# Two-part matmuls of 512 columns in the up slabs of the expert layer, with the sum of the halves on VectorE

**Profiler page.** One profiled execution on the slowest core, in us unless ns is written; L12 is line 12 of the kernel. 1 busy time (PEld: TensorE's weight loads), 2 busy tenths in 40 slices (PEclk: granted clock), 3 DMA queues, 4 the chain that ended last, 5 costly groups with the idle time before them and its releaser, 6 DMA issues.

```text
span 1674.8 us, 34396 instructions
## 1 busy us (share of the span) xinstructions
PE 1657.1 (99%) x10855; PEld 1499.6 (90%) x10855; DVE 1309.1 (78%) x2404; ACT 1024.4 (61%) x1620; POOL 135.5 (8%) x121
## 2 busy tenths in 40 slices
PE   8999999999999999999999999999999999999998
PEld 7999899999999999988888888999888888888886
DVE  7867865899877777777777777899777778978776
ACT  7757555767556666655454554765566557766555
POOL 0035200444000000000000000210000000000000
PEclk9999999999999999999999999999999999999999
DMA  6543464777755555477777877542455554346553
GB/s 214 174 151 104 150 226 143 234 228 226 236 189 173 175 175 177 153 249 241 241 248 252 254 246 243 194 152 88 151 166 196 190 189 155 102 162 197 190 191 113
DMA packets 113614, 315.65 MB, mean 188 GB/s; under 512 B 12832, under 2 KB 44832, under 8 KB 113296
## 3 DMA queue, kind: packets, MB, share of 16 engines
q1 hardware_dynamic: 112032, 310.43, 57.4%
q0 software_dynamic: 1200, 4.07, 0.8%
q10 hardware_dynamic: 320, 0.34, 0.1%
HBM read 296.43 MB, written 18.35 MB: 188 GB/s over the span
## 4 chain that ended last, share of the span: by engine, by line
PE 94%; DVE 3%; ACT 2%; issue 1%; DMA 0%; ACTq 0%; DVEq 0%
PE bank L273 12%; PE bank L274 12%; PE bank L275 12%; PE bank L342 11%; PE bank L343 11%; PE bank L344 11%; PE bank L294 9%; PE bank L298 4%; PE bank L1591 3%; PE bank L2085 2%; PE bank L334 1%; PE bank L336 1%; PE bank L335 1%; DVE wlo L245 1%; PE bank L1287 1%
## 5 line engine op out<-in xcount | busy, mean ns | idle before, releaser
L245 DVE TENSOR_TENSOR wlo<-raw,whi 128x1024 fp32r<-128x1024 f32 x499 | 615.4, 1235 | 120.0 <-ACT whi L237 114.0
L237 ACT ACTIVATE whi<-raw 128x1024 fp32r<-128x1024 f32 x524 | 550.5, 1052 | 19.4 <-PE bank L336 11.4
L273 PE MATMUL bank<-x,whi 128*128 128x256 f32 (+3 forms) x1712 | 499.7, 292 | 0.7 <-DVE x L723 0.3
L275 PE MATMUL bank<-x,wlo 128*128 128x256 f32 (+3 forms) x1712 | 484.2, 283 | 0.0
L274 PE MATMUL bank<-x,whi 128*128 128x256 f32 (+3 forms) x1712 | 483.9, 283 | 0.0
L273 PEld LDWEIGHTS bank<-x,whi 128*128 128x128 f32 x1712 | 326.2, 191 | 3.9 <-issue 1.8
L274 PEld LDWEIGHTS bank<-x,whi 128*128 128x128 f32 x1712 | 326.8, 191 | 0.3
L275 PEld LDWEIGHTS bank<-x,wlo 128*128 128x128 f32 x1712 | 326.1, 190 | 0.0
L342 PE MATMUL bank<-whi,yhi 128*128 128x512 f32 x816 | 319.4, 391 | 1.2 <-DVE ylo L2433 1.1
L343 PE MATMUL bank<-wlo,yhi 128*128 128x512 f32 x816 | 318.1, 390 | 0.0
L344 PE MATMUL bank<-whi,ylo 128*128 128x512 f32 x816 | 317.6, 389 | 0.0
(11 more groups left out here) (354 smaller groups left out, 1777.0 us busy)
## 6 DMA issues: line engine op xcount, KB each, us to landing
raw<-in_stream SPq DMA_DIRECT2D x524, 512.0 KB, 3.6
act_spill<-h SPq DMA_DIRECT2D x124, 128.0 KB, 3.3
h<-act_spill SPq DMA_DIRECT2D x124, 128.0 KB, 3.7
h<-in_x SPq DMA_DIRECT2D x2, 512.0 KB, 5.0
arena<-in_keys POOLq DMA_DIRECT2D x1, 1024.0 KB, 5.9
h_spill<-h SPq DMA_DIRECT2D x1, 1024.0 KB, 6.2
arena<-h_spill POOLq DMA_DIRECT2D x8, 128.0 KB, 3.7
arena<-in_g_final POOLq DMA_DIRECT2D x4, 128.0 KB, 3.7
```

The lines of the kernel that those rows point to most:

```text
L237: nc.scalar.activation(whi[:, q * 1024:(q + 1) * 1024], raw[:, q * 1024:(q + 1) * 1024], ACT.Copy).then_inc(hi_ready, 1)
L245: nc.vector.tensor_tensor(wlo[:, q * 1024:(q + 1) * 1024], raw[:, q * 1024:(q + 1) * 1024], whi[:, q * 1024:(q + 1) * 1024].bitcast(F32), ...
L273: nc.tensor.matmul(bank[b][:, 0:T], whi[:, w], xhi[:, x], start=k == 0, stop=False)
L275: last = nc.tensor.matmul(bank[b][:, 0:T], wlo[:, w], xhi[:, x], start=False, stop=k == KT - 1)
```

**Old kernel.**

| what | value |
|---|---|
| profiled execution, its own time | 1676.54 us |
| its span in the trace | 1674.8 us |
| granted TensorE clock, mean | 0.998 |
| busy: TensorE, VectorE, ScalarE, GpSimd | 99%, 78%, 61%, 8% |
| chain that ended last, by engine | TensorE 94%, VectorE 3%, ScalarE 2%, issue 1% |
| wait of TensorE for the first `ylo` of L2433 (output projection after the expert layer) | 1.1 us, once |
| wait of TensorE for L2190 at the first wide slab (L334) | 0.6 us, once |
| split by VectorE (L245), mean of one | 1.235 us |
| split by GpSimd (L253), mean of one, 290 to 655 us | 2.424 us, 24 of them |
| VectorE busy in 410 to 450 us (searches) | 38.57 of 40 us |

**Computes.**

```python
def peer_ffn(n, w_q, sub_keys, expert_u, expert_v):
    ...
    v_half, i_half = lax.top_k(s, PEER_TOPK)            # s: token x 8 heads x 2 sides x 128 keys
    cand = v_half[:, :, 0, :, None] + v_half[:, :, 1, None, :]
    best, pos = lax.top_k(cand..., PEER_TOPK)
    ...
    u = expert_u[eb]
    act = gelu(einsum('td,tkd->tk', xb, u), approximate=False) * gb
    return einsum('tk,tkd->td', act, expert_v[eb])
```

**Patch.** All up slabs up to number 126 go from `up` to `up_halves`, which the later layers already use: each of eight `whi` tiles is multiplied with xhi and xlo side by side (512 columns, into the two halves of the bank), and each of eight `wlo` tiles with xhi (256 columns, added to the second half). The two halves are then summed outside TensorE: ScalarE copies the second half into HR (`half_out`), VectorE adds the first (`half_sum`, which frees the bank), and ScalarE applies gelu in place (`half_gelu`, one slab behind). GpSimd may take three of four splits in the searches where it took one of two. The spills wait on the gelu's own semaphore. Apart from that, `up_wide` takes its four banks in the order in which they come free, and `y(0)` of the output projection comes ahead of `split(15)` on VectorE. H0 is 0.

```diff
@@ -322,18 +322,18 @@
             pe.wait_ge(lo_ready, n0 + k + 1)
-            for tt in range(TT):
+            for b in sorted(range(4), key=lambda b: banks_out[b] if banks_out else b):
+                tt, nh = b // 2, b % 2
                 x = slice(k * SEQ + tt * P, k * SEQ + (tt + 1) * P)
-                for nh in range(2):
-                    if bank_free is not None:
-                        pe.wait_ge(bank_free, 2 * tt + nh + 1)
-                    if banks_out is not None:
-                        pe.wait_ge(up_evac, banks_out[2 * tt + nh])
-                    o = bank[2 * tt + nh][:, :]
-                    w = slice(q * 1024 + nh * 512, q * 1024 + (nh + 1) * 512)
-                    nc.tensor.matmul(o, xhi[:, x], whi[:, w], start=k == 0, stop=False)
-                    nc.tensor.matmul(o, xhi[:, x], wlo[:, w], start=False, stop=False)
-                    last = nc.tensor.matmul(o, xlo[:, x], whi[:, w], start=False, stop=k == KT - 1)
+                if bank_free is not None:
+                    pe.wait_ge(bank_free, b + 1)
+                if banks_out is not None:
+                    pe.wait_ge(up_evac, banks_out[b])
+                o = bank[b][:, :]
+                w = slice(q * 1024 + nh * 512, q * 1024 + (nh + 1) * 512)
+                nc.tensor.matmul(o, xhi[:, x], whi[:, w], start=k == 0, stop=False)
+                nc.tensor.matmul(o, xhi[:, x], wlo[:, w], start=False, stop=False)
+                last = nc.tensor.matmul(o, xlo[:, x], whi[:, w], start=False, stop=k == KT - 1)
             last.then_inc(slabs_done, 1)
@@ -1511,12 +1512,12 @@
             for k in range(E1):
-                if k % 2 == 0:
+                if k % 4 != 3:
                     beside = 0.0
                     if k + 1 < 58 and sum(u[0] for u in wide[w:]) > 2.8:
                         by_pool.add(k + 1)
                         beside = 2.6
-                spent = max(spent, 2.85 * (k - 1)) + (0.0 if k in by_pool else 1.25)
+                spent = max(spent, 2.85 * (k - 1)) + (0.0 if k in by_pool else 1.25) + (0.45 if k > H0 else 0.0)
                 taken.append([])
@@ -1564,8 +1565,14 @@
             pe.wait_ge(s("scores_in"), 6)
-            up(pe, N_U, U_U, 0, 0, 4, SEQ, x_ready=lo_base(T_WQ, 1))
-            steps(pe, COLS_AT - 1, 4, lambda i, r: up(pe, N_U + 1, U_U + 1, i, r, 4, SEQ))
+            if H0:
+                up(pe, N_U, U_U, 0, 0, 4, SEQ, x_ready=lo_base(T_WQ, 1))
+            else:
+                up_halves(pe, N_U, U_U, 0, 0, 4, x_ready=lo_base(T_WQ, 1))
+            if H0:
+                steps(pe, H0 - 1, 4, lambda i, r: up(pe, N_U + 1, U_U + 1, i, r, 4, SEQ))
+            k1 = max(H0, 1)
+            steps(pe, COLS_AT - k1, 4, lambda i, r: up_halves(pe, N_U + k1, U_U + k1, i, r, 4))
@@ -1593,7 +1600,7 @@
             def step(i, r):
-                up(pe, N_U + E1, U_U + E1, i, r, 4, SEQ, between=lambda: pair(i, r, 0))
+                up_halves(pe, N_U + E1, U_U + E1, i, r, 4, between=lambda: pair(i, r, 0))
                 pair(i, r, 1)
@@ -1634,25 +1641,47 @@
+            def half_out(k0, i, r):
+                q = (k0 + r) % 4
+                act.wait_ge(slabs_done, at(N_U + k0, i, r, 4) + 1 + RING)
+                act.wait_ge(spill_sem(q), rounds(k0, i, r, 4) * 16 + 16)
+                nc.scalar.activation(HR[:, q * SEQ:(q + 1) * SEQ], bank[(U_U + k0 + r) % 2][:, SEQ:2 * SEQ], ACT.Copy)\
+                    .then_inc(s("u_half"), 1)
+            def half_gelu(k0, i, r):
+                q = slice((k0 + r) % 4 * SEQ, ((k0 + r) % 4 + 1) * SEQ)
+                act.wait_ge(up_evac, at(U_U + k0, i, r, 4) + 1 + 2)
+                nc.scalar.activation(HR[:, q], HR[:, q], ACT.Gelu).then_inc(s("u_act"), 1)
             def step1(i, r):
                 split_hi(act, N_U + AHEAD, i, r, 4)
                 gelu(N_U, U_U, i, r)
-            steps(act, E1 - 12, 4, step1)
-            for k in range(E1 - 12, COLS_AT):
+            def step_halves(k):
+                split_hi(act, N_U + k + AHEAD, 0, 0, 4)
+                half_out(k, 0, 0)
+                if k > H0:
+                    half_gelu(k - 1, 0, 0)
+            steps(act, min(H0, E1 - 12), 4, step1)
+            for k in range(min(H0, E1 - 12), COLS_AT):
                 if k == E1 - 10:
                     act.wait_ge(s("gate_x"), 1)
                     nc.scalar.activation(GATE, GATE, ACT.Exp).then_inc(s("gate_e"), 1)
                     act.wait_ge(s("lb_x"), 2)
                     nc.scalar.activation(LBE, LBE, ACT.Exp).then_inc(s("lb_e"), 1)
-                split_hi(act, N_U + k + AHEAD, 0, 0, 4)
-                gelu(N_U + k, U_U + k, 0, 0)
+                if k < H0:
+                    split_hi(act, N_U + k + AHEAD, 0, 0, 4)
+                    gelu(N_U + k, U_U + k, 0, 0)
+                else:
+                    step_halves(k)
             act.wait_ge(s("cols_tr"), 1)
             act.wait_ge(s("h_spilled"), 16)
             nc.scalar.activation(GT_COLS, bank[5][:, 0:SEQ], ACT.Copy).then_inc(s("gate_cols"), 1)
             for k in range(COLS_AT, E1):
-                split_hi(act, N_U + k + AHEAD, 0, 0, 4)
-                gelu(N_U + k, U_U + k, 0, 0)
+                step_halves(k)
             act.wait_ge(s("cols"), 1)
@@ -1664,16 +1693,20 @@
             split_hi(act, N_U + E1 + AHEAD, 0, 0, 4)
-            gelu(N_U + E1, U_U + E1, 0, 0)
+            half_out(E1, 0, 0)
+            half_gelu(E1 - 1, 0, 0)
             def step2(i, r):
                 split_hi(act, N_U + E1 + 1 + AHEAD, i, r, 4)
                 g_out(i, r)
-                gelu(N_U + E1 + 1, U_U + E1 + 1, i, r)
+                half_out(E1 + 1, i, r)
+                half_gelu(E1, i, r)
             steps(act, SCAT - 1, 4, step2)
             g_out(0, SCAT - 1)
+            half_gelu(E1 + SCAT - 1, 0, 0)
@@ -1828,20 +1861,29 @@
+            def half_sum(k0, i, r):
+                q = slice((k0 + r) % 4 * SEQ, ((k0 + r) % 4 + 1) * SEQ)
+                dve.wait_ge(s("u_half"), at(k0 - H0, i, r, 4) + 1)
+                nc.vector.tensor_tensor(HR[:, q], HR[:, q], bank[(U_U + k0 + r) % 2][:, 0:SEQ], ALU.add)\
+                    .then_inc(up_evac, 1)
             dve.wait_ge(s("sixteen"), TOPK)
             for k in range(E1):
                 if not pool_splits(k):
                     if k and pool_splits(k - 1):
                         dve.wait_ge(lo_ready, N_U + k + AHEAD)
                     split_lo(dve, N_U + k + AHEAD, 0, 0, 4)
+                if k > H0:
+                    half_sum(k - 1, 0, 0)
                 for kind, tt, arg in UNITS_AT[k]:
                     unit(kind, tt, arg)
                 if k == E1 - 8:
                     gates()
                 if k == COLS_AT + 1:
                     columns()
-            def one_token(i, r, y):
-                n = i * (4 * TPS) + r * TPS + y
+            def one_token(k0, i, r, y):
+                n = i * (4 * TPS) + (k0 + r) * TPS + y
                 dve.wait_ge(s("hot_free"), n - 2 + 1 + TPS)
@@ -1855,28 +1897,35 @@
-            def step(i, r):
-                one_token(i, r, 0)
-                one_token(i, r, 1)
-                split_lo(dve, N_U + E1 + AHEAD, i, r, 4)
-                one_token(i, r, 2)
-                one_token(i, r, 3)
-                four_tokens(1, i, r)
+            def step(k0, i, r):
+                one_token(k0, i, r, 0)
+                one_token(k0, i, r, 1)
+                if k0:
+                    split_lo(dve, N_U + E1 + k0 - 1 + AHEAD, i, r, 4)
+                half_sum(E1 + k0 - 1, i, r)
+                one_token(k0, i, r, 2)
+                one_token(k0, i, r, 3)
+                four_tokens(k0 + 1, i, r)
             four_tokens(0, 0, 0)
-            steps(dve, SCAT - 1, 4, step)
+            step(0, 0, 0)
+            steps(dve, SCAT - 2, 4, lambda i, r: step(1, i, r))
             last = SCAT - 1
             for y in range(TPS):
-                one_token(last // 4, last % 4, y)
+                one_token(last, 0, 0, y)
                 if y == 1:
-                    split_lo(dve, N_U + KEYS - 2 + AHEAD, 0, 0, 4)
+                    split_lo(dve, N_U + KEYS - 3 + AHEAD, 0, 0, 4)
+                    half_sum(E1 + last - 1, 0, 0)
+            split_lo(dve, N_U + KEYS - 2 + AHEAD, 0, 0, 4)
+            half_sum(E1 + last, 0, 0)
             def prod(k0, i, r):
                 k = at(k0, i, r, 4)
                 q, b = (k0 + r) % 4, (D_V + k0 + r) % 2
                 if isinstance(k, int) and k < KEPT:
-                    dve.wait_ge(up_evac, U_U + KEYS - KEPT + k + 1 + 2)
+                    dve.wait_ge(s("u_act"), E1 - H0 + SCAT - KEPT + 1 + k + 1) if k < KEPT - 1 else \
+                        dve.wait_ge(up_evac, U_U + KEYS + 2)
                 else:
@@ -1955,17 +2004,20 @@
-            def put(i, r):
-                sp.wait_ge(up_evac, at(U_U, i, r, 4) + 1 + 2)
-                sp.dma_start(act_dram(i, r), HR[:, r * SEQ:(r + 1) * SEQ]).then_inc(spill_sem(r), 16)
-            def store(i, r):
```

(27 more changed lines are left out.)

**Predicted.** The prediction took TensorE to bound the kernel, busy all the time. It summed 1676.4 + 13 - 6.5 + 2 - 0.5 - 1.7 to about 1682 us and predicted 1681 us, 8 times in 10 between 1667 and 1693.

**After the run.** The edit cost 1.8% of the run time.

The changed kernel takes 1707.3 us (median of four, 1704.7 to 1708.8) against 1676.5 us before: the ratio is 1.0182, with a 95% interval of 1.0165 to 1.020. It is 31 us slower.

A forecast was written before the change was run, and what follows sets the result against it.

The forecast's parts named there:

- The two terms for stalls of TensorE: In the searches: 13 us for sums behind VectorE's splits, and perhaps 2 us more because VectorE is nearly always busy.
- A slab's matmuls shrink from 2.87 to 2.77 us, 12.5 us at most.: Up slabs on TensorE: 0.1 us less for each of 127 slabs; the sum counts 6.5 us of it in the searches.
- A sum behind a split ends 3.5 us after the slab's end where 2.77 is wanted, 0.7 us each, 13 us in all.: Searches: TensorE stalls wherever VectorE splits; 13 slabs standing alone cost 9.5 us, about ten at the end 3.6 us.
- VectorE, busy 37.5 of 40 us in the searches, adds perhaps 2 us.: Searches: VectorE's high busy time costs perhaps 2 us on top of the stalls behind splits.
- The scatter step stays at about 3.75 us.: Scatter: tokens 2 and 3 come at about 4.05 us, wanted at 3.9; the step was 3.76 us, so nothing is gained.
- The earlier y(0) and the reordered banks give back 1.1 and 0.6 us.: Output projection and wide slabs: y(0) ahead of a split gains 1.1 us, the new bank order 0.6 us.

**Why the kernel became slower by 31 us where 5 were forecast.**

The main cause is the addition of the two halves on VectorE during the searches. Without it on slabs 0 to 58 the kernel took 1671.3 us instead of 1707.3, and with those slabs computed the old way 1673.5 us; both are faster than the 1676.5 us of before. The addition is only 0.42 us, but it stands in VectorE's in-order queue, and it must be done before TensorE can start the slab after next. It is late for two reasons, which were told apart by runs: it stands behind VectorE's own split of a later weight (with the sum put first, 19.1 us less), and behind search work (with the search units for the expert numbers left out, 16.1 us less; with both, 33.0 us less).

The forecast was 1681 us; the terms of its sum add up to 1682.7. The two terms for stalls of TensorE were 13 and 2 us, and the runs gave 19.1 and 16.1.

Point by point:

- *A slab's matmuls shrink from 2.87 to 2.77 us, 12.5 us at most.* The direction held and the size nearly: 2.79 us measured where nothing stalls, about 0.09 us saved per slab.
- *A sum behind a split ends 3.5 us after the slab's end where 2.77 is wanted, 0.7 us each, 13 us in all.* The mechanism was right and is what the run with the sum first showed. The sum of slab 7, for one, did end 3.53 us after the slab's end (310.91 against 307.38 us). The size was low: 0.90 us for each slab that stands alone, and 19.1 us in all. The half clock after longer waits (some 7.4 us in the changed kernel), which that run in part removes, was not in the sum at all.
- *VectorE, busy 37.5 of 40 us in the searches, adds perhaps 2 us.* This is the step that failed. Search work ahead of the sums cost 16.1 us, not 2. VectorE's load was read as a share of busy time, but what counts is how long a piece of work stands between two sums. About 9.4 us came from one block: the planner that places the search units (`plan()`) fills one step for each slab up to a limit and drops the rest in step 55. The sums took its total from 158.1 us (limit 159.6) to 165.4 us, and the rest became a block of units for which TensorE waited 7.2 us, with a slab at half clock behind it. That could have been counted from the diff: 55 sums of 0.45 us come in, and only 14 splits of 1.25 us go to GpSimd. Another 6.1 us came at two slabs (29 and 37) whose sums stood behind some 4.6 us of search work. No run kept the sums and these units and placed them otherwise, so the gain of a better plan is not shown.
- *GpSimd's larger share frees VectorE.* It does, by 14 splits of 1.22 us, but search units beside GpSimd's splits take longer. One product of 2048 bf16 elements, which takes 1.22 us alone, took 3.31 us there. The four largest forms of the units for the numbers cost 20.7 us in all, 15.0 before, so 5.7 us of VectorE's time. With the first 59 slabs computed the old way and a larger share for GpSimd (32 splits, 24 before) the kernel lost nothing by it. With the sums it can reach TensorE: the slowed product stood ahead of the sum for which slab 29 waited 2.19 us. No run kept the sums with GpSimd's old share, so its part of the 16.1 us is not known.

```profile
369.46 1.22 DVE L1799 TENSOR_TENSOR arena<-arena 128x2048 bf16<-128x2048 bf16 x1
...
369.73 3.22 POOL L253 TENSOR_TENSOR wlo<-raw,whi 128x1024 fp32r<-128x1024 f32 x1 [0.39 <-ACT whi L237]
...
370.72 3.31 DVE L1808 TENSOR_TENSOR arena<-arena 128x2048 bf16<-128x2048 bf16 x1
```

- *The scatter step stays at about 3.75 us.* It fell from 3.76 to 3.70, for 3.6 us in 63 steps. The prediction put the sum behind a split that waits for ScalarE's newest `whi`; the diff takes that split one step later there, so VectorE never waits for it (before, 29.7 us in 64 steps). The same deferral was not made in the searches. This miss was in the helpful direction.
- *The earlier y(0) and the reordered banks give back 1.1 and 0.6 us.* With `y(0)` ahead of a split on VectorE, TensorE's wait for `ylo` at the start of the output projection fell from 1.1 to 0.7 us. The wait of 0.6 us at the first wide slab went, but a wait of 0.5 us for VectorE came up behind it. Together that is about 0.5 us where 1.7 was forecast.

With four banks instead of two for the first 59 slabs the kernel took 1695.4 us, 12 us less. There TensorE ran 28 us ahead of the changed kernel up to slab 58, and then waited 5.60 us for VectorE's gates and 5.98 us for a sum. More banks took away the waits for single sums, but not the work that VectorE was behind with. What stays open is how much of that backlog comes from ScalarE, whose gelu waited 72.1 us for sums where it was 16.1 us, in front of the splits that VectorE needs. A kernel with the gelu moved behind the split was not tried.

**What to carry to other kernels.**

Work that frees a buffer should go first in its engine's queue; a sum of 0.42 us behind a split of 1.22 us cost 0.9 us of TensorE time at every such slab. When a change adds work to an engine that is planned to a limit, add up the plan against that limit and look at where the planner puts the remainder; the mean busy share does not show it. And cost a wait of TensorE by the distance of like instructions, not by the listed idle time (0.90 against 0.63 us), and add the slab at half clock that may follow.

**What the runs showed of the hardware.**

- Two fp32r matmuls of 256 columns took 0.238 us by pitch, one of 512 took 0.2275 to 0.230: putting both parts of x in one matmul saves only about 10 ns of each pair.
- VectorE and GpSimd can hold each other up in both directions: GpSimd's split that starts beside a bf16 comparison of VectorE (369.46 to 370.68 us above) took 3.22 us instead of 2.42, the bf16 product behind it 3.31 us instead of 1.22, and with four banks an addition of two 256-element fp32 operands in SBUF took 2.68 us, 0.42 alone. The half sums, with one operand in PSUM, took 409 to 423 ns in all 127 cases.

```profile
327.28 2.41 POOL L253 TENSOR_TENSOR wlo<-raw,whi 128x1024 fp32r<-128x1024 f32 x1 [0.34 <-ACT whi L237]
327.30 2.68 DVE L1776 TENSOR_TENSOR arena<-arena 128x256 f32<-128x256 f32 x1
```

The Trainium skill, "SBUF — State Buffer", section "SBUF: two separate sides", says that the port pair the two engines share is an exclusive lock held for a whole instruction, taken also by a VectorE op with two SBUF inputs. These rows agree: the addition starts 0.02 us after GpSimd's split and ends 0.29 us behind it. In the changed kernel seven slowed additions of this form all end 0.27 to 0.29 us behind a split.
